# Hybrid decoder step: up matmuls of an expert placed ahead of the preceding expert's down matmuls, late blocks split in two

### What does this kernel compute?

```python
D_MODEL = 1024; N_EXPERTS = 32; TOP_K = 4; D_FF = D_MODEL
def moe_ffn(h, router_w, router_b, w_gate_up, b_gate_up, w_down, b_down):
    logits = (h @ router_w).astype(jnp.float32) + router_b.astype(jnp.float32)
    top_logit, top_idx = lax.top_k(logits, TOP_K)
    gate = jax.nn.softmax(top_logit, axis=-1)
    ...
    def expert_block(args):                  # the tokens xe of expert e
        xe, e = args
        gu = xe @ w_gate_up[e] + b_gate_up[e]
        gt, up = jnp.split(gu, 2, axis=-1)
        gt = jnp.minimum(gt, SWIGLU_LIMIT)
        up = jnp.clip(up, -SWIGLU_LIMIT, SWIGLU_LIMIT)
        act = (up + 1.0) * (gt * jax.nn.sigmoid(SWIGLU_ALPHA * gt))
        return act @ w_down[e] + b_down[e]
    ...
    return jnp.einsum('nk,nkd->nd', gate.astype(y.dtype), y)
```

### What was edited?

On the PE, up(e+1) is placed before down(e), so the loop over pairs is unrolled by hand into a prologue (up of expert 0), 15 rounds and an epilogue. The gates are transposed after the first up, and the bias of w_down goes through the first pair's combine, whose operands the kernel before set to zero. The combine stays in the first half of a round and the gather in the second; the epilogue has no gather. A late block has an up half (gather, up, activation, transposes, in buffers of its own), run after up(e) and down(e-1), and a down half, run after down(e). Second and further blocks of an expert run in a loop behind all experts, where the weights are loaded again; a new flag skips that loop. The load queue keeps its order. The gate weights are computed after the first tokens are moved, and the store of delta_s is issued by ScalarE in place of GpSimd. ScalarE and VectorE follow the PE's order (left out below, as are the buffers).

```diff
@@ sync: refill @@
-            def refill(e, p, up_too=True):
+            def refill(e, p):
                 later = sp.value_load(flags[0:1, bass.ds(e * LATER, 1)], min_val=0, max_val=1)
                 with sp.If(later):
                     sp.reg_add(blocks, blocks, 1)
...
+                    sp.wait_ge(sem("late_h_mm"), sp.snap(blocks))
+                    sp.sem_inc(sem("late_released"), 1)
+                for r in range(KD // 2):
+                    sp.wait_ge(sem("h_mm"), KD // 2 * e + (r + 1))
+                    load_gu(e + 2, p, (r,))
+                refill_down(e, later)
+
+            def refill_down(e, later):
+
                 sp.wait_ge(sem("y_mm"), e + 1)
                 sp.sem_inc(sem("late_released"), 1)
                 with sp.If(later):
                     sp.wait_ge(sem("late_y_mm"), sp.snap(blocks))
                     sp.sem_inc(sem("late_released"), 1)
                 load_dn(e + 1)
@@ gpsimd @@
-                if t == 0:
-                    pool.wait_ge(sem("s_s_done"), H)
-                    pool.dma_start(delta_s.rearrange("s h k v -> k (s h) v"), s0).then_inc(sem("s_s_out"), 16)
@@ scalar @@
+            act.wait_ge(sem("s_s_done"), H)
+            act.dma_start(delta_s.rearrange("s h k v -> k (s h) v"), s0).then_inc(sem("s_s_out"), 16)
+            for t in range(NT):
+                exp_top(t)
@@ tensor @@
-            pe.wait_ge(sem("gates_ready"), 2)
-            turn_gates(0)
-            turn_gates(1).then_inc(sem("gates_mm"), 1)
-            pe.wait_ge(sem("gmT_ready"), 1)
-            bias(0)
-            pe.wait_ge(sem("gates_ready"), NT)
-            turn_gates(2).then_inc(sem("gates_mm"), 1)
...
             def late_up(m, p):
...
+                pe.wait_ge(sem("late_act_ready"), m + 1)
+                for c in range(2):
                     for t in range(NT):
+                        pe.matmul(ps[2 * LATE * c:2 * LATE * (c + 1), 2, tok(t)], late_pg[rows(t), t],
+                                  ident[rows(t), rows(t)], start=True, stop=True)
+                for j in range(4):
+                    i = turn(heads(1, P, 2 * LATE)[:, j], spread(actb[0:2 * LATE], j))
                 i.then_inc(sem("late_t_mm"), 1)
                 pe.wait_ge(sem("late_gt_ready"), m + 1)
...
             gather_half(0, 2)
-            pe.wait_ge(sem("gmT_ready"), 2)
             gather_half(1, 0)
-            bias(1)
-            bias(2)
             pe.wait_ge(sem("routed"), 1)
...
+            pe.wait_ge(sem("xg_ready"), 2)
+            up_both(0, 0, 16)
+            pe.wait_ge(sem("gates_ready"), NT)
+            for t in range(NT):
+                m = turn_gates(t)
+            m.then_inc(sem("gates_mm"), 1)
+            turn_act(0)
+            late_ups(0, 0, 1)
+            with expert_loop(pe, 0, E // 2 - 1) as i:
+                pe.wait_ge(sem("gt_ready"), 3 * i + 1)
+                up_both(2 * i + 1, 1, 16 * i + 16)
+                combine_pair(i)
+                down(2 * i, 3 * i + 1)
+                pe.wait_ge(sem("p_ready"), i + 2)
+                pe.wait_ge(sem("clamped"), 2 * i + 2)
+                gather_half(0, 0)
+                turn_act(2 * i + 1)
+                pe.wait_ge(sem("y_ready"), 2 * i + 2)
+                gather_half(1, 2)
+                pe.wait_ge(sem("xg_ready"), 2 * i + 3)
+                turn_pair(i)
+                late_downs(2 * i, 3 * i + 2)
+                late_ups(2 * i + 1, 1, 3 * i + 3)
+                pe.wait_ge(sem("xg_ready"), 2 * i + 4)
+                pe.wait_ge(sem("gt_ready"), 3 * i + 3)
+                up_both(2 * i + 2, 0, 16 * i + 32)
+                down(2 * i + 1, 3 * i + 2)
+                turn_act(2 * i + 2)
+                late_downs(2 * i + 1, 3 * i + 4)
+                late_ups(2 * i + 2, 0, 3 * i + 4)
+
+            i = E // 2 - 1
+            pe.wait_ge(sem("gt_ready"), 3 * i + 1)
+            up_both(E - 1, 1, 16 * i + 16)
+            combine_pair(i)
+            down(E - 2, 3 * i + 1)
+            turn_act(E - 1)
+            turn_pair(i)
+            late_downs(E - 2, 3 * i + 2)
+            late_ups(E - 1, 1, 3 * i + 3)
+            pe.wait_ge(sem("y_ready"), E)
+            down(E - 1, 3 * i + 2)
+            late_downs(E - 1, 3 * i + 3)
...
@@ vector, before the tokens are moved @@
             largest(0)
-            weights(0)
...
             largest(1)
-            weights(1)
             largest(2)
-            weights(2)
...
             move_half(0, 2, 0)
             move_half(1, 0, 0)
...
+            for t in range(NT):
+                weights(t)
+            place(2, sem("p_ready"))
```

More of the change, by code:

```diff
@@ L162, in hybrid_step @@
         gates = take(NT, E + 1)
-        flags = take(E * LATER).bitcast(I32)
+        flags = take(E * LATER + 1).bitcast(I32)
+        late_g = take(N)
         bias_at = at[0]
@@ L377, in _ @@
             sp.wait_ge(sem("do_mm"), KD)
+            sp.wait_ge(sem("zeros"), 5)
             sp.dma_start(bdn[0:E], b_down).then_inc(sem("ld_rw"), 16)
@@ L442, in _ @@
                     refill(2 * i + p, p)
-            refill(E - 2, 0, up_too=False)
-            sp.dma_start(fg, final_g.rearrange("(o n) -> o n", o=1).to_broadcast([P, D])).then_inc(sem("ld_fg"), 16)
+            later = sp.value_load(flags[0:1, bass.ds((E - 2) * LATER, 1)], min_val=0, max_val=1)
+            with sp.If(later):
+                sp.reg_add(blocks, blocks, 1)
+                sp.sem_inc(sem("late_released"), 1)
+            refill_down(E - 2, later)
+            sp.wait_ge(sem("h_mm"), KD // 2 * (E - 1))
+            with sp.If(later):
+                sp.wait_ge(sem("late_h_mm"), sp.snap(blocks))
+                sp.sem_inc(sem("late_released"), 1)
+            sp.dma_start(fg, final_g.rearrange("(o n) -> o n", o=1).to_broadcast([P, D])).then_inc(sem("ld_fg"), 16)
+            later = sp.value_load(flags[0:1, bass.ds((E - 1) * LATER, 1)], min_val=0, max_val=1)
+            with sp.If(later):
+                sp.reg_add(blocks, blocks, 1)
+                sp.sem_inc(sem("late_released"), 1)
+            full = sp.value_load(flags[0:1, E * LATER:E * LATER + 1], min_val=0, max_val=1)
+            with sp.If(full):
+                sp.wait_ge(sem("h_mm"), KD // 2 * E)
+                sp.wait_ge(sem("y_mm"), E)
+                sp.sem_inc(sem("late_released"), 1)
+                with sp.Fori(0, E) as e:
+                    more = sp.value_load(flags[0:1, bass.ds(e * LATER + 1, 1)], min_val=0, max_val=1)
+                    with sp.If(more):
+                        sp.wait_ge(sem("late_y_mm"), sp.snap(blocks))
+                        load_gu(e, 1)
+                        load_dn(e)
+                        with sp.Fori(1, LATER) as b:
+                            f = sp.value_load(flags[0:1, bass.ds(e * LATER + b, 1)], min_val=0, max_val=1)
+                            with sp.If(f):
+                                sp.reg_add(blocks, blocks, 1)
+                                sp.sem_inc(sem("late_released"), 1)
             for i, t in enumerate(LAST_ORDER):
@@ L456, in _ @@
             pool.memset(qext[:, :, 0:SW - 1], 0.0).then_inc(sem("zeros"), 1)
+            pool.memset(gT, 0.0).then_inc(sem("zeros"), 1)
+            pool.memset(ysb, 0.0).then_inc(sem("zeros"), 1)
             for j in range(CC):
@@ L703, in late_down @@
                 act.wait_ge(sem("late_y_mm"), m + 1)
-                act.activation(late_y, ps[:, 2, :], ACT.Copy).then_inc(sem("late_y_ready"), 1)
-            act.wait_ge(sem("routed"), 1)
[L708 to L735, removed]
@@ new lines, in late_down, with late_ups, late_downs @@
+                act.activation(late_y, ps[:, 1, :], ACT.Copy).then_inc(sem("late_y_ready"), 1)
+            def late_ups(e):
+                later = act.value_load(flags[0:1, bass.ds(e * LATER, 1)], min_val=0, max_val=1)
+                with act.If(later):
+                    late_up(act.snap(blocks))
+                    act.reg_add(blocks, blocks, 1)
+            def late_downs(e):
+                later = act.value_load(flags[0:1, bass.ds(e * LATER, 1)], min_val=0, max_val=1)
+                with act.If(later):
+                    late_down(act.snap(downs))
+                    act.reg_add(downs, downs, 1)
@@ new lines, in sigmoid, with keep_y @@
+            def sigmoid(e):
+                act.wait_ge(sem("clamped"), e + 1)
+                act.activation(actb, tmp, ACT.Sigmoid, scale=ALPHA).then_inc(sem("sig"), 1)
+            def keep_y(e, p):
+                act.wait_ge(sem("y_mm"), e + 1)
+                act.activation(ysb[SLOTS * p:SLOTS * (p + 1), 0], ps[0:SLOTS, 2, :], ACT.Copy)
+                act.activation(ysb[SLOTS * p:SLOTS * (p + 1), 1], ps[SLOTS:P, 2, :],
+                               ACT.Copy).then_inc(sem("y_ready"), 1)
@@ new lines, in keep_act, with odd @@
+            def keep_act(turned):
+                act.wait_ge(sem("t_mm"), turned)
+                act.activation(actT, heads(1, P, P), ACT.Copy).then_inc(sem("gt_ready"), 1)
```

(194 more changed lines are left out.)

81 lines of the change are left out of this document (18 added, 63 removed).

### Where does the old version spend its time?

The page is one execution under the profiler, slowest core; times in us unless marked ns, Lnnn a source line. Parts: engine busy times, 40 slices in busy tenths (PEclk is TensorE's granted clock), DMA queues, the critical chain, the costliest instruction groups (busy, mean ns, idle before and its releaser), DMA issues.

```text
span 1454.9 us, 18015 instructions
## 1 busy us (share of the span) xinstructions
PE 1336.0 (92%) x6784; PEld 643.7 (44%) x6785; DVE 397.5 (27%) x972; ACT 203.4 (14%) x337; POOL 76.3 (5%) x62
## 2 busy tenths in 40 slices
PE   6997996996999899999998899999999999998986
PEld 4775765894454333333343334334334333333332
DVE  2497557335361101201111102101201211021103
ACT  2111153210030101111010101011111011010102
POOL 5302001002130000000000000000000000000000
PEclk9998997987989999999998999999999999999999
DMA  9658312014469999999976899999999999999731
GB/s 228 148 141 79 114 58 58 1 59 168 177 244 427 381 418 413 428 429 427 430 327 272 350 392 430 429 428 428 430 427 430 428 428 428 429 428 429 336 131 38
DMA packets 41370, 445.50 MB, mean 306 GB/s; under 512 B 5392, under 2 KB 6560, under 8 KB 16528
## 3 DMA queue, kind: packets, MB, share of 16 engines
q1 hardware_dynamic: 38240, 436.95, 74.9%
q0 software_dynamic: 2368, 5.82, 1.6%
q10 hardware_dynamic: 720, 2.12, 0.7%
HBM read 440.47 MB, written 4.39 MB: 306 GB/s over the span
## 4 chain that ended last, share of the span: by engine, by line
PE 78%; DMA 12%; DVE 4%; ACT 2%; issue 2%; POOL 0%; ACTq 0%; SPq 0%; DVEq 0%
PE ps L1132 26%; PE ps L1147 15%; PE ps L774 10%; DMA arena<-in_w_down 10%; PE ps L1106 6%; PE ps L1154 4%; PE ps L993 2%; DMA arena<-in_w_main 1%; PE ps L986 1%; PE ps L880 1%; PE ps L1127 1%; PE ps L913 1%; PE ps L904 1%; PE ps L916 1%; PE ps L932 1%
## 5 line engine op out<-in xcount | busy, mean ns | idle before, releaser
L1132 PE MATMUL ps<-arena 128*64 128x512 f32 (+1 forms) x2176 | 467.7, 605 | 0.0
L1132 PEld LDWEIGHTS ps<-arena 128*64 128x64 f32 (+1 forms) x2176 | 155.8, 138 | 292.7 <-issue 287.4
L1147 PE MATMUL ps<-arena 128*64 128x512 f32 x1024 | 236.3, 613 | 34.7 <-ACT arena L716 18.4
L1605 DVE TENSOR_SCALAR arena<-ps 128x512 f32<-128x512 f32 (+1 forms) x34 | 23.5, 691 | 767.7 <-PE ps L1132 767.7
L774 PE MATMUL ps<-arena 128*128 128x320 f32 x576 | 161.7, 444 | 14.5 <-DMA arena<-in_w_main 8.9
L1147 PEld LDWEIGHTS ps<-arena 128*64 128x64 f32 x1024 | 74.1, 140 | 175.3 <-issue 160.7
L774 PEld LDWEIGHTS ps<-arena 128*128 128x128 f32 x576 | 112.4, 196 | 63.4 <-issue 19.3
L1106 PE MATMUL ps<-arena 128*128 128x128 bf16 (+1 forms) x1216 | 99.9, 220 | 1.5 <-ACT arena L714 1.5
L1106 PEld LDWEIGHTS ps<-arena 128*128 128x128 bf16 x1216 | 73.5, 98 | 38.9 <-issue 15.9
L712 ACT ACTIVATE arena<-arena 128x512 f32<-128x512 f32 x32 | 20.2, 630 | 458.6 <-DVE arena L1605 458.6
L1154 PE MATMUL ps<-arena 128*128 128x512 f32 (+1 forms) x204 | 80.2, 609 | 1.3 <-ACT arena L722 1.3
(11 more groups left out here) (300 smaller groups left out, 944.9 us busy)
## 6 DMA issues: line engine op xcount, KB each, us to landing
arena<-in_w_gate_up SPq DMA_DIRECT2D x128, 2048.0 KB, 19.5
arena<-in_w_down SPq DMA_DIRECT2D x64, 2048.0 KB, 14.5
arena<-in_w_main SPq DMA_DIRECT2D x40, 512.0 KB, 3.7
arena<-in_w_merge_out SPq DMA_DIRECT2D x1, 3072.0 KB, 10.1
arena<-in_w_conv_out POOLq DMA_DIRECT2D x1, 2048.0 KB, 10.5
arena<-in_w_delta_out SPq DMA_DIRECT2D x1, 2048.0 KB, 7.8
out_delta_s<-arena POOLq DMA_DIRECT2D x1, 2048.0 KB, 29.6
arena<-in_xT SPq DMA_DIRECT2D x1, 1280.0 KB, 6.7
```

The source lines that it names most:

```text
L1132: m = pe.matmul(outs[q], tokens[:, k // 4, k % 4], w[:, k, q * 512:(q + 1) * 512], start=False, stop=(k == KD - 1))
L1147: m = pe.matmul(ps[SLOTS * c:SLOTS * (c + 1), 2, :], actT[:, k % 4, a:a + SLOTS], dn[:, k, c * 512:(c + 1) * 512], start=(k == 0), stop=(k ...
L1605: ts(tmp[0:n], gate, LIMIT, None, ALU.min).then_inc(clamped, 1)
```

### What were the times without the change?

| | |
|---|---|
| median of 3 runs | 1460.29 us (1457.76 to 1460.63) |
| profiled execution | 1457.01 us, span 1454.9 us |
| PE busy | 1336.0 us (92%) |
| weight loads on the PE (PEld) | 643.7 us (44%) |
| DVE, ACT, POOL busy | 397.5, 203.4, 76.3 us |
| HBM read | 440.47 MB, 306 GB/s over the span |
| chain that ended last | PE 78%, DMA 12%, DVE 4%, ACT 2% |

### Did it help?

New time over old: 1.0046, so close to no change.

The changed kernel takes 1465.54 us (median; 1461.69 to 1467.39) against 1458.62 us: 1.0046 of the kernel before, 95% interval 1.0024 to 1.0068. Its profiled execution took 1464.38 us with a span of 1462.6 us, 7.7 us more than before. PE is busy 1317.9 us (18 us less), and DMA holds 21% of the chain that ended last in place of 12%.

The account below looks back on a forecast made before the run. It took the weight stream to bound the long middle, with gains possible at the edges and late blocks: -3 + 0 - 19 + 8 = -14 us, 2 us more for shorter waits, 1444 us; no range, counter-case near 1472 us.

Parts of the forecast that it names:

- the start: Before the first up: bias matmuls (3.77 and 2.92 us) go, the queue runs dry for a while; 3 us of 6.7 kept.
- the end: After the last limiting w_down: work moved ahead or dropped gives -19 us, exposed activation and last load give back 8 us.
- shorter waits: At the PE in the last experts: waits get shorter, 2 us more gained.
- a new order inside the loop buys little: Steady middle: an expert's 12.6 MB take 29.3 us at 429 GB/s and the PE needs less, so reordering gains little.
- The middle: Late block in the middle: w_gate_up released early, w_down held past the next up; same stream loss, moved: 0 us.
- strongest counter-case: Two late blocks each idle the queue 12 us longer, exposed activation and last load cost twice; near 1472 us, no chance given.
- -19: End: expert 30's up (13.73 us) is done before the last limiting w_down, and a needless gather (5.30 us) goes.
- +8: End, given back: uncovered activation of expert 30's late block, about 4 us, and the later-requested last w_down, about 4 us.
- uncovered activation: Expert 30's late block: five steps of about 0.69 us with handovers, no longer covered by a down matmul, about 4 us.
- the last w_down: End: requested only after the last up, 9.8 us against some 5 us of PE work, costing about 4 us.

### Why was the prediction wrong?

The forecast was 1444 us: 14 us less for the start and the end, and 2 us more for shorter waits. The change made the kernel 7 us slower, because its first down now comes one up later, and with it the first request that waits for a down. The w_down of expert 1 is asked for at 502.5 in place of 475.5 us, and the middle and the end give back only 19.3 of these 27.0 us.

**The step that failed: the start.** The prediction booked 6.7 us of bias matmuls as removed. It saw that the second w_down would be asked for only after two ups and the queue run dry, but set only 3.7 us against it, worked out from no row, and kept a gain of 3 us. The trace has the price. The first up ends 5.0 us later (466.7 against 461.7 us), since its last weights wait for the store of delta_s, which ScalarE issues at 425.1 us where GpSimd issued it at 417.4. From there to the first down it takes 28.4 us in place of 6.1: the activation in the open (6.7 us), the up of expert 1 (17.1 us with its bias matmuls, at a granted clock of 0.80 from 450 to 500 us, so partly at the lower of its two levels, 1.2 GHz, after the PE had waited 12.8 us for that load) and the combine (4.65 us). The bias matmuls were no gain, since the PE then stood waiting for the last weights. The start came to +27.0 us, not -3.

**Why it is not made good.** Each w_down is asked for after the preceding down, and between two such requests the queue brings one w_gate_up and one w_down, 12.6 MB, 29.3 us at 429 GB/s. From 436 to 546 us it brought some 12.6 MB less than in the kernel before, 29 us at that rate; this is an estimate from the rates of three stretches, 361, 130 and 385 GB/s in place of 426, 380 and 418. With the late blocks left out, the queue moved 428 to 429 GB/s in both kernels in the stretches read between 700 and 1300 us, and the way from the first to the thirtieth request took 847.1 us in the kernel before and 843.9 in the changed one. The kernel before goes by the PE there, 58.1 us per pair of experts. The new order needs only 56.3 us on the PE, but from 741 us on it waits for loads, and a pair takes 58.7 us. So, as the prediction said, a new order inside the loop buys little; but by the same premise a later first request stays a later last request, and that it did not carry to the start. With the late blocks left out the change cost 20 us.

**The middle.** The prediction booked 0 for the late block of expert 10: the same loss of stream, moved. With late blocks the middle became 8.5 us shorter, without them 3.2 us. The 8.5 us are not firm: from 475 to 1350 us the PE's unnamed waits (those for which the trace names no cause) were 2.9 us where the kernel before had 11.3, and in a second execution of the changed kernel, with 10.4 us of them, the middle was 2.3 us shorter. But the late blocks were not the loss, since without them the change cost more, not less. The prediction's strongest counter-case had them as the loss (12 us more for each of two blocks, 1472 us; its own terms add up to about 1476). Its time was near; its reason was not what the runs showed.

**The end.** This step held in its sum: -19 and +8 were forecast, -11 together, and the part behind the last request but one became 10.8 us shorter (11.1 in the second execution). The uncovered activation was about right: from 1384.66 to 1388.22 us, 3.6 us for an estimate of 4. The PE waited 5.5 us for the last w_down, also for an estimate of 4, and the down behind that wait took 8.7 us where the last down of the kernel before took 7.1. Against this, an unnamed wait of 4.0 us that the kernel before had at 1403.9 us is gone, which was not forecast. So the match of the sum is in part luck.

**Shorter waits in the last experts**, 2 us: not there. From 988 to 1325 us the chain runs by loads of w_gate_up (39 us in each pair), and the PE's load waits from 475 to 1350 us came to 12.6 us, where the kernel before had 7.6. What the PE saved went into waiting.

**What stays open.** The start was located by the request times of two pairs of runs, and the late blocks were ruled out by leaving them out; that an undone start wins the time back was not shown. Making the first down come 16.5 us earlier took 1494.8 us, with 34.0 us of unnamed waits at the PE, against 3.8 and 11.3 in the two executions of the changed kernel, most likely for instruction loads. Putting the store back on GpSimd let it land only 1.5 us earlier, and the first request came no earlier. Taking the store's wait away moved the first request by 4 us only, and no gain could be measured. Moving the store alone in the kernel before made the first request 7.0 us later, and its time lies between 3 us less and 7 us more: neither shown nor excluded. Asking in the order of release filled the dry queue and gained nothing (1484.5 against 1472.3 us for the changed kernel beside it): it put a needed w_down behind a w_gate_up, and it had 17.6 us of unnamed waits against 11.3.

### What carries over to other kernels?

When a buffer is refilled after its last use, moving that use later moves a whole chain of requests later. Read the request times of the load queue in the trace, split the span at the first and the last of them, and price the start, the pace and the end each by itself. If the pace is the stream's, work moved ahead of the first request must be won back at the end or it is lost; in the one run that tried it, bytes brought early did not help where they were not the next ones needed.

### What did the runs show of the hardware?

Peeling one round off the PE's loop put waits of about 5.3 us into later rounds, with one 16 KB packet (0.02 MB) of the instruction queue in each wait looked at, and the PE's waits of this kind grew to 34.0 us in all, from 3.8 and 11.3 us in two executions of the kernel without the peeling. That these are waits for instructions is read from the packets and not tested by itself. The Trainium skill, "Runtime: NRT & Kernel Launch", section "Instruction fetch mechanics", says that engines fetch instructions in blocks of 16 KiB and that a taken branch to a block not at hand stalls for a load. The trace agrees in the size of the packet: nine of them from 540 to 760 us moved 0.15 MB. The price of such a wait in a kernel with a full load queue, some 5 us, is from the runs. Behind such a wait the up took 15.35 us where it takes 13.73: the engine had idled, and the granted clock from 550 to 600 us was 0.93, part of it at 1.2 GHz, against 1.00 (2.4 GHz throughout) in the changed kernel.
